# The 32x32 chunk inverse of the RWKV recurrence formed whole, instead of applied in halves

## The edit

The inverse of the whole 32x32 chunk is formed as tiles (`tt`): `lp` = lower block times `p4`, `pn` = `p4` transposed by a product with the identity, `tt` = `lp` applied to `pn`, plus `pn`. It is applied to the scores of r and to b (`trb`), and the result is used with `rhs` directly. The mask `m_lot` (above the diagonal) becomes `m_lo` (below it), with three more selects and two more additions on GpSimd ahead of the loop.

```diff
-                masked("lot", 4, AT_LT, "m_lot", 0)
+                masked("lo", 4, AT_L, "m_lo")
...
@@ ScalarE, in the loop
-                act.wait_ge(*rw_pe.at("y1", it))
-                act.activation(M["y1"][0:RB].rearrange("p h k -> p (h k)"),
-                               psum[0:RB, 4, 0:512], ACT.Copy).then_inc(S["rw_scalar"], 1)
+                act.wait_ge(*rw_pe.at("pn", it))
+                act.activation(M["pn"][0:RB], four(5, 0), ACT.Copy).then_inc(S["rw_scalar"], 1)
@@ VectorE, in the loop
                 serve()
+                dve.wait_ge(*rw_pe.at("lp", it))
+                dve.tensor_copy(M["lp"][0:RB], four(4, 0)).then_inc(S["rw_vector"], 1)
                 serve()
-                dve.wait_ge(*rw_pe.at("zm", it))
-                dve.tensor_copy(zz[0:RB].rearrange("p h k -> p (h k)"),
-                                psum[0:RB, 5, 0:512]).then_inc(S["rw_vector"], 1)
+                dve.wait_ge(*rw_pe.at("tm", it))
+                dve.wait_ge(*rw_act.at("pn", it))
+                dve.tensor_tensor(M["tt"][0:RB], four(4, 0), M["pn"][0:RB], ALU.add) \
+                    .then_inc(S["rw_vector"], 1)
                 serve()
-                dve.wait_ge(*rw_pe.at("xm", it))
-                dve.tensor_tensor(M["uu"][0:RB].rearrange("p a h k -> p h a k"),
-                                  psum[0:RB, 4, 0:512].rearrange("p (h a k) -> p h a k", h=4, a=2),
-                                  M["y1"][0:RB].rearrange("p h (a k) -> p h a k", a=2), ALU.add) \
+                dve.wait_ge(*rw_pe.at("tb", it))
+                dve.tensor_copy(M["trb"][0:RB], psum[0:RB, 4, 0:AT_TB + 256]) \
                     .then_inc(S["rw_vector"], 1)
                 serve()
@@ TensorE, in the loop
                 pe.wait_ge(*rw_dve.at("p4", it))
+                each_tile(M["lo"], tile_of("p4"), 4, 0)
+                each_tile(M["p4"], lambda s, h: M["ident32"][s], 5, 0)
+                fill()
+                pe.wait_ge(*rw_dve.at("lp", it))
+                pe.wait_ge(*rw_act.at("pn", it))
+                each_tile(M["lp"], tile_of("pn"), 4, 0)
+                fill()
+                pe.wait_ge(*rw_dve.at("t", it))
+                each_tile(M["tt"], tile_of("rbt"), 4, 0)
+                each_tile(M["tt"], lambda s, h: b_tok[s, 64 * h:64 * h + 64], 4, AT_TB, 64)
+                fill()
+                pe.wait_ge(*rw_dve.at("trb", it))
                 pe.wait_ge(*rw_act.at("rhs_v", it))
-                each_tile(M["p4"], tile_of("rhs"), 4, 0, P)
-                fill()
-                pe.wait_ge(*rw_act.at("y1_out", it))
-                each_tile(M["lot"], tile_of("y1"), 5, 0, P)
-                fill()
-                pe.wait_ge(*rw_dve.at("z", it))
-                each_tile(M["p4"], tile_of("rhs"), 4, 0, P)
-                fill()
-                pe.wait_ge(*rw_dve.at("u", it))
...
-                by_head(u_part(0), tile_of("rbt"), AT_RU, RC, True, True)
-                by_head(u_part(0), b_part, AT_MT, 64, False, True)
-                by_head(u_part(1), tile_of("rbt"), AT_Y, RC)
+                by_head(rhs_part(0), t_rbt, AT_RU, RC, True, True)
+                by_head(rhs_part(0), t_b, AT_MT, 64, False, True)
+                by_head(rhs_part(1), t_rbt, AT_Y, RC)
                 by_head(tok(kv, 1), tile_of("rkt"), AT_Y, RC)
-                by_head(b_part, u_part(1), AT_ST, 64)
+                by_head(t_b, rhs_part(1), AT_ST, 64)
```

More of the change, by code:

```diff
@@ L123, in two_blocks @@
     landed = [S[f"raw_landed_{j}"] for j in range(NSLOT)]
-    rw_pe = Tally(S["rw_tensor"], "l ak l2 l2t tab tkv l4 l4t p2m akv l8 p3m p4m y1 zm xm um "
+    rw_pe = Tally(S["rw_tensor"], "l ak l2 l2t tab tkv l4 l4t p2m akv l8 p3m p4m lp pn tm tr tb um "
                                   "step0 step1 step2")
-    rw_dve = Tally(S["rw_vector"], "ldt ld lot rbt akt rkt p1 l2_out l4t_out p2 p3 p4 z u ru mt")
-    rw_act = Tally(S["rw_scalar"], "l2t_out rhs_a b_tok kv l4_out rhs_v l8_out y1_out")
+    rw_dve = Tally(S["rw_vector"], "ldt ld lo rbt akt rkt p1 l2_out l4t_out p2 p3 p4 lp t trb ru mt")
+    rw_act = Tally(S["rw_scalar"], "l2t_out rhs_a b_tok kv l4_out rhs_v l8_out pn")
     ssd_pe = Tally(S["ssd_tensor"], "dt_turned cb_made b_turned")
@@ L137, in two_blocks @@
     MADE_SCAN = MADE_UPTO + 2
-    MADE_RWKV = MADE_SCAN + 5 + 12 + 8 + 1 + 3
+    MADE_RWKV = MADE_SCAN + 5 + 15 + 10 + 1 + 3
     NORM_SIGNALS = dict(sq=4, add=5, ss=1, ms=1, inv=1, rstd=1, hi=16, lo=16)
@@ L265, in two_blocks @@
     M.update(shared([
-        *[(n, [4, RC], F32) for n in ("ldt", "lot", "rbt", "akt", "rkt", "ld", "l2", "l2t", "l4",
-                                      "l4t", "l8", "p1", "p2", "p3", "p4")],
-        ("rhs", [4, P], F32), ("y1", [4, P], F32), ("uu", [2, 4, 64], F32),
+        *[(n, [4, RC], F32) for n in ("ldt", "lo", "rbt", "akt", "rkt", "ld", "l2", "l2t", "l4",
+                                      "l4t", "l8", "p1", "p2", "p3", "p4", "lp", "pn", "tt")],
+        ("rhs", [4, P], F32), ("trb", [12 * RC], F32),
         ("b_tok", [2 * P], F32), ("kv_tok", [2, 2 * P], F32), ("ru", [2, RB], F32),
@@ L271, in two_blocks @@
         ("ident32", [RC], F32), ("ident64", [64], F32),
-        ("m_ldt", [RB], F32), ("m_lot", [RB], F32), ("m_r", [RB], F32), ("m_a", [RB], F32),
+        ("m_ldt", [RB], F32), ("m_lo", [RB], F32), ("m_r", [RB], F32), ("m_a", [RB], F32),
         ("m_ld", [RB], F32),
@@ L283, in two_blocks @@
     y_sq = M["diag"][:].rearrange("p a (b t) -> p (a b) t", t=T1)
-    zz = M["rhs"]
     Z = M["z"]
@@ L314, in four @@
         return psum[0:RB, bank, at:at + 4 * RC].rearrange("p (h t) -> p h t", t=RC)
-    AT_LT, AT_L, AT_P2 = 0, 128, 128
+    AT_LT, AT_L, AT_P2, AT_TB = 0, 128, 128, 128
     AT_RU, AT_MT, AT_ST, AT_Y = 0, 64, 192, 320
@@ L596, in _ @@
             select(sk, sk, [[0, RT // RC], [1, RC]], ALU.is_gt, 0.0, 0, 0)
-            for n in ("m_ldt", "m_lot", "m_r", "m_a", "m_ld"):
+            for n in ("m_ldt", "m_lo", "m_r", "m_a", "m_ld"):
                 pool.memset(M[n][0:RB], 1.0).then_inc(S["made"], 1)
@@ L620, in _ @@
             beyond("m_ld", ALU.is_gt, -1)
+            same("m_lo", RC)
+            beyond("m_lo", ALU.is_gt, -1)
             def plus(dst, a, b, op=ALU.add):
@@ L630, in fold @@
                 plus(m[0:RB, 0:RC], m[0:RB, 0:RC], m[0:RB, 2 * RC:RB])
-            for n in ("m_ldt", "m_r", "m_a", "m_ld"):
+            for n in ("m_ldt", "m_r", "m_a", "m_ld", "m_lo"):
                 fold(M[n])
-            plus(M["m_lot"][0:RB, 0:RC], M["m_a"][0:RB, 0:RC], M["m_ldt"][0:RB, 0:RC], ALU.subtract)
+            plus(M["m_lo"][0:RB, 0:RC], M["m_lo"][0:RB, 0:RC], M["m_ld"][0:RB, 0:RC], ALU.subtract)
             i32 = M["ident32"][0:RB]
@@ L2440, in _ @@
                 unit(u + 16 + j, j, g0 % 2, act_hi, act_lo, 4 * j, T2, j == 0, j == 3)
-            uu, mt, st = M["uu"], M["mt"], M["state"]
+            mt, st = M["mt"], M["state"]
             b_tok, kv, ru = M["b_tok"], M["kv_tok"], M["ru"]
@@ L2628, in tok, with rhs_part, t_rbt, t_b @@
                     return lambda s, h: t[s, k, 64 * h:64 * h + 64]
[L2630 to L2634, removed]
-                by_head(u_part(0), tile_of("rbt"), AT_RU, RC, True, True)
-                by_head(u_part(0), b_part, AT_MT, 64, False, True)
-                by_head(u_part(1), tile_of("rbt"), AT_Y, RC)
+                def rhs_part(k):
+                    return lambda s, h: M["rhs"][s, h, 64 * k:64 * k + 64]
+                def t_rbt(s, h):
+                    return M["trb"][s, RC * h:RC * h + RC]
+                def t_b(s, h):
+                    return M["trb"][s, AT_TB + 64 * h:AT_TB + 64 * h + 64]
+                by_head(rhs_part(0), t_rbt, AT_RU, RC, True, True)
+                by_head(rhs_part(0), t_b, AT_MT, 64, False, True)
+                by_head(rhs_part(1), t_rbt, AT_Y, RC)
                 by_head(tok(kv, 1), tile_of("rkt"), AT_Y, RC)
-                by_head(b_part, u_part(1), AT_ST, 64)
+                by_head(t_b, rhs_part(1), AT_ST, 64)
                 by_head(tok(kv, 0), tok(kv, 1), AT_ST, 64).then_inc(S["rw_tensor"], 1)
```

## The program it belongs to

```python
def step(s, inp):
    r_t, w_t, k_t, v_t, a_t, b_t = inp
    sa = jnp.einsum('bhvk,bhk->bhv', s, a_t)
    s = s * w_t[:, :, None, :] + sa[..., None] * b_t[:, :, None, :] \
        + v_t[..., None] * k_t[:, :, None, :]
    y_t = jnp.einsum('bhvk,bhk->bhv', s, r_t)
    return s, y_t
```

## The kernel as it stood

| what | value |
|---|---|
| time, median of 3 (2686.87 to 2689.96) | 2687.17 us |
| profiled execution, its time / its span | 2689.15 us / 2687.4 us |
| TensorE matmul busy | 2540.7 us (95%) |
| VectorE busy | 1701.2 us (63%) |
| ScalarE busy | 1189.9 us (44%) |
| chain that ended last | TensorE 84%, VectorE 9% |

### One profiled run, no edit

How to read it: one execution, slowest core, us unless ns; L and a number is a source line. 1 busy time by engine, 2 the same in 40 slices (tenths; PEclk the granted TensorE clock), 3 DMA queues, 4 the chain that set the end, 5 groups by cost and what they waited for, 6 DMA issues and landing times.

```text
span 2687.4 us, 60235 instructions
## 1 busy us (share of the span) xinstructions
PE 2540.7 (95%) x25051; PEld 2422.7 (90%) x25051; DVE 1701.2 (63%) x2131; ACT 1189.9 (44%) x1398; POOL 112.6 (4%) x112
## 2 busy tenths in 40 slices
PE   7999876999999999999899999999699999999998
PEld 7899855999999999999889888989699999999996
DVE  6675665766666666668655555545656666666666
ACT  4344532454454454445532333334344444444444
POOL 1000000100000000001200000000500000000000
PEclk8999977999999999999999999999799999999999
DMA  6455421565555555555533333335365656556563
GB/s 188 147 174 156 128 79 63 184 188 185 186 184 184 187 183 185 187 182 151 157 104 104 96 104 96 104 104 181 95 204 186 185 183 186 182 185 186 182 186 125
DMA packets 396937, 420.27 MB, mean 156 GB/s; under 512 B 15311, under 2 KB 372403, under 8 KB 396403
## 3 DMA queue, kind: packets, MB, share of 16 engines
q1 hardware_dynamic: 396306, 416.46, 50.4%
q10 hardware_dynamic: 496, 1.84, 0.2%
HBM read 416.14 MB, written 2.10 MB: 156 GB/s over the span
## 4 chain that ended last, share of the span: by engine, by line
PE 84%; DVE 9%; PEld 2%; ACT 2%; issue 1%; POOL 1%; DMA 0%; ACTq 0%; DVEq 0%; SPq 0%; POOLq 0%; PEldq 0%
PE psum L2097 23%; PE psum L2098 22%; PE psum L2099 22%; PE psum L2113 3%; PE psum L2111 3%; PE psum L2112 3%; PE psum L2452 3%; DVE w_lo L1113 2%; ACT w_hi L666 1%; DVE head_r L1225 1%; DVE act_lo L1151 1%; PEld psum L2099 1%; PEld psum L2097 1%; PEld psum L2098 1%; PE psum L2622 1%
## 5 line engine op out<-in xcount | busy, mean ns | idle before, releaser
L2097 PE MATMUL psum<-act_hi,w_hi 128*128 128x256 f32 (+4 forms) x4880 | 1410.5, 289 | 73.4 <-DVE act_lo L1151 17.3
L2098 PE MATMUL psum<-act_lo,w_hi 128*128 128x256 f32 (+4 forms) x4880 | 1386.4, 284 | 0.0
L2099 PE MATMUL psum<-act_hi,w_lo 128*128 128x256 f32 (+4 forms) x4880 | 1382.6, 283 | 2.9 <-issue 2.9
L666 ACT ACTIVATE w_hi<-raw 128x1024 fp32r<-128x1024 f32 x788 | 828.8, 1059 | 1073.3 <-PE psum L2099 923.2
L1113 DVE TENSOR_TENSOR w_lo<-raw,w_hi 128x1024 fp32r<-128x1024 f32 x788 | 961.3, 1234 | 532.0 <-ACT w_hi L666 531.5
L2097 PEld LDWEIGHTS psum<-act_hi,w_hi 128*128 128x128 f32 (+1 forms) x4880 | 930.8, 191 | 94.9 <-issue 37.8
L2099 PEld LDWEIGHTS psum<-act_hi,w_lo 128*128 128x128 f32 (+1 forms) x4880 | 932.0, 191 | 2.7 <-issue 2.7
L2098 PEld LDWEIGHTS psum<-act_lo,w_hi 128*128 128x128 f32 (+1 forms) x4880 | 931.8, 191 | 2.3 <-issue 1.0
L2097 PE MATMUL psum<-ff_hi,w_hi 128*128 128x256 f32 x640 | 182.1, 285 | 8.1 <-DVE resid L1134 4.6
L2098 PE MATMUL psum<-ff_lo,w_hi 128*128 128x256 f32 x640 | 180.8, 283 | 0.0
L2099 PE MATMUL psum<-ff_hi,w_lo 128*128 128x256 f32 x640 | 180.7, 282 | 0.0
(11 more groups left out here) (363 smaller groups left out, 1802.2 us busy)
## 6 DMA issues: line engine op xcount, KB each, us to landing
raw<-in_w_in SPq DMA_DIRECT2D x188, 512.0 KB, 3.9
raw<-in_w_up SPq DMA_DIRECT2D x176, 512.0 KB, 3.7
raw<-in_w_down SPq DMA_DIRECT2D x176, 512.0 KB, 4.3
raw<-in_w_gate_up SPq DMA_DIRECT2D x176, 512.0 KB, 3.5
raw<-in_w_out SPq DMA_DIRECT2D x64, 512.0 KB, 4.7
x_rows<-in_x SPq DMA_DIRECT2D x2, 1024.0 KB, 6.2
out_x<-out_rows SPq DMA_DIRECT2D x8, 256.0 KB, 2.3
raw<-in_w_in SPq DMA_DIRECT2D x4, 384.0 KB, 3.3
```

The costliest lines, as they stand in the source:

```text
L666: act.activation(w_hi[:, slot], raw[:, slot], ACT.Copy).then_inc(S["hi_done"], 1)
L2097: pe.matmul(out_, wh, xh, start=first and r == 0, stop=False)
L2098: pe.matmul(out_, wh, xl, start=False, stop=False)
L2099: mm = pe.matmul(out_, wl, xh, start=False, stop=last and r == RK - 1)
```

## Expected

The prediction took TensorE's occupied time as the bound: 1.23 us saved an iteration, about 15 us in twelve, less 1 to 3 us for waits on VectorE, giving 2674 us, range 2669 to 2682 us.

## On the chip

New time over old: 0.9956, so close to no change.

| | before | after |
|---|---|---|
| median of 5 runs each | 2689.96 us (2686.87 to 2693.90) | 2677.96 us (2675.91 to 2682.22) |
| span of the profiled execution | 2687.4 us | 2674.3 us |
| TensorE matmul busy | 2540.7 us | 2523.6 us |
| VectorE / ScalarE busy | 1701.2 / 1189.9 us | 1698.8 / 1184.2 us |

The ratio is 0.9956, with a 95% interval of 0.9941 to 0.9971: 12.0 us faster. The spans of the two profiled executions differ by 13.1 us.

A forecast was written before the change was run, and what follows sets the result against it.

The forecast's parts named there:

- what the products occupy from start to next start: On TensorE, each iteration: 3.00 us removed, 1.77 us added, a balance of 1.23 us, about 15 us in twelve.
- The lengths that it gave for the slots: The three changed slots of each iteration become about 1.8 to 2.2 us long instead of 2.5 or more.
- That TensorE bounds the loop: Mid-loop, TensorE is busy 349.46 of 355.00 us, so its occupied time counts; VectorE is busy 201.37, ScalarE 118.02.
- The masks on GpSimd: They are made ahead of the loop, off the path; no cost was given for them.
- waits on VectorE's copy of `lp`: In the three shorter slots, TensorE now waits for VectorE where ScalarE brought y1; 1 to 3 us given back.
- The rival: VectorE's in-order side work delays lp, tt, trb: 36 x 0.6 = 22 us lost against 15 gained, 2694 us; slower 0.04.
- The time forecast: Whole kernel: 2674 us, range 2669 to 2682; chance of faster by over 0.2% 0.88, within 0.2% 0.08.

## Review

### Why the prediction was right

The main cause of the measured outcome, 12.0 us less, is the time that the products of 32x32 tiles occupy TensorE. Three products of 128 columns in each of 12 iterations were replaced by four of 32 and one of 64, and the three slots that hold them (a slot is such a group of products and the projection rows behind it) fell from 102.63 to 89.63 us in all, by 13.0 us. With two of the old products cut to 32 columns and nothing else made cheaper, the kernel before went from 2688.64 to 2675.16 us.

- The prediction added up what the products occupy from start to next start: 3.00 us removed and 1.77 us added, 1.23 us an iteration. That held. In an undisturbed iteration the three slots lost 0.37, 0.63 and 0.18 us, 1.18 us together, where the sum said 0.40, 0.65 and 0.18. The lengths that it gave for the slots, about 1.8 to 2.2 us instead of 2.5 or more, do not follow from that sum and did not come: the medians went from 2.80, 2.63 and 2.63 us to 2.42, 2.01 and 2.45 us. A group of 24 matmul records (12 products) of 191 ns each occupies 0.25 us, so its records overlap. The Trainium skill, TensorEngine Tiling (Array Packing), section Key Properties, says that tiles operate independently. The trace is in line with it but does not single it out, as the records of large matmuls, which take the whole array, overlap too (0.28 us long and 0.12 us apart).
- That TensorE bounds the loop, so that nearly all of it is gained, held. With VectorE's steps `lp` and `tt` and ScalarE's `pn` widened again by 0.42 us each, the kernel kept its time (ratio to the kernel before 0.9960 against 0.9956). With one 128-wide product an iteration put into the kernel after, 8 to 9 of the 12 us were gone.
- The masks on GpSimd, five more instructions ahead of the loop, were forecast to be off the path. No wait of TensorE or VectorE for them shows.
- The prediction gave back 1 to 3 us for waits on VectorE's copy of `lp` and the steps behind it. This step missed its cause, and that its size came out (14.8 us by the sum over products less the 12.0 measured is 2.8) is luck. TensorE waited for none of these steps beyond 0.49 us in the first iteration, as long as before. Two other things took its place. In two of the 36 slots TensorE met waits of 0.44 and 0.41 us on evictions of projection groups (`k_cur`, `gate_c`), and these two slots gained only 0.13 and 0.12 us instead of 0.63. And TensorE's gaps without any wait, put down to "issue", grew from 2.9 to 5.9 us in the loop, in slots that the change does not touch.
- The rival, that VectorE comes 0.6 us late in each of the 36 slots and the time is 2694 us, fell: VectorE stood idle 1.76 and 1.31 us ahead of `tt` and `trb` in the iteration that was read, and added vector work of 0.42 us ahead of `lp` and of `tt` moved nothing.
- The time forecast, 2674 us, was 4 us under the measured median. Of that, 2.8 us is the median of the kernel before, which was 2687.17 us over the first three runs and 2689.96 us over five. The other 1.2 us is the gain, forecast at 13.2 us from the first median and measured at 12.0.

### What to carry to other kernels

A triangular inverse applied to a wide right side can be cheaper formed whole and applied to the narrow operands that follow, if the engine that does it has no slack: count columns, not products, and take the price from start-to-next-start distances and not from durations. Ask next what the shortened slots come too early for; here it was an accumulator that another group's eviction still held. Look also at TensorE's gaps elsewhere in the loop: they grew from 2.9 to 4.7 us with 288 more matmuls and to 4.5 us with shorter slots alone. To see whether a gain is one engine's time, cut that engine's work alone, and put the other engines' old work back.

### What the runs showed of the hardware that was not expected

Three kernels whose TensorE lists in the loop are equally long (the kernel after, the same with wider vector steps, and the kernel before with 24 more matmuls an iteration) have a gap in the same products of the same iteration. Timelines of the three, in this order:

```profile
1554.98 0.34 PE L2626 MATMUL psum<-kv_tok 32*64 32x64 f32 x7 [1.23 <-issue]
```
```profile
1553.72 0.34 PE L2635 MATMUL psum<-kv_tok 32*64 32x64 f32 x7 [1.00 <-issue]
```
```profile
1560.29 0.33 PE L2633 MATMUL psum<-kv_tok 32*64 32x64 f32 x4 [1.23 <-issue]
```

The kernel before and the one with two of its products cut to 32 columns, whose lists are also equally long, have none there, but both have one three iterations later, at one and the same place. Timelines of the two:

```profile
1670.98 0.59 PE L2099 MATMUL psum<-act_hi,w_lo 128*128 128x260 f32 x1 [2.47 <-issue]
1671.37 0.42 PE L2097 MATMUL psum<-act_hi,w_hi 128*128 128x260 f32 x1
1671.58 0.42 PE L2098 MATMUL psum<-act_lo,w_hi 128*128 128x260 f32 x1
```
```profile
1664.50 0.39 PE L2099 MATMUL psum<-act_hi,w_lo 128*128 128x260 f32 x1 [2.60 <-issue]
```

The gaps shown here lie in or right behind the densest stretch of small tiles, where a group of 24 matmul records takes 0.25 us. The place alone does not make a gap: the kernel with two products cut has three more, of 0.47 to 0.58 us, where the kernel before has none.

The traces tell what the places have in common. Counted in records of TensorE (weight loads and matmuls), the nine gaps over 0.15 us of the kernel after follow each other in steps of 768, 767, 1537, 1535, 1537, 1536, 1535 and 1537, which are 3 or 6 times 256 to within one record; the steps in the other five kernels are multiples of 256 as well, to within two. The queue for instructions moves packets of 16 KiB, 68 of them in the loop before for 17456 such records and 73 after for 18620, which is one for 257 and for 255. And each of the 36 "issue" gaps in the loops of the six kernels traced here ends 2.2 to 2.9 us after such a packet began; of the moments of a loop taken at random, 12 to 14% lie so. This is read from traces; no run here changed the loads themselves.

The Trainium skill, Runtime: NRT & Kernel Launch, section Instruction fetch mechanics, says that instructions are refilled in blocks of 16 KiB, which are 256 instructions, and that the cost of crossing such a boundary is mostly hidden. The traces agree on the block. In these loops 2.9 to 6.3 us are not hidden: where small tiles follow each other densely, TensorE goes through 288 records in about 1.7 us, less than the 2.2 to 2.9 us from the start of a packet to the end of its gap. The kernel before with 288 more matmuls got only 0.46 us from them in their own slots and 1.8 us more of these gaps. But more instructions are not needed for it: with two products cut and none added the gaps were 4.5 us against 2.9 us.

Such a gap can cost twice. Behind the one of 2.47 us, eleven large matmuls came 0.22 us apart instead of 0.12 us (second and third row of that fence): the lower of the clock's two levels, 1.2 GHz instead of 2.4. The windows before the gap and behind it show it as a granted clock of 1.00 and 0.50, the third last number:

```profile
1660.00:1667.00 7.00, 7.00 (x145) 6.19 (x145) 4.80 (x9) 1.25 (x2) 0.00 (x0) 1.00 0.33 83
1671.30:1673.60 2.30, 2.30 (x12) 2.30 (x12) 0.00 (x0) 0.00 (x0) 0.00 (x0) 0.50 0.68 178
```

The length of a gap alone does not decide: in the kernel after with a 128-wide product added, a gap of 1.41 us and one of 1.15 us were followed by such a stretch, and the gaps of 1.23 us shown above were not. What decides stays open.
